# Expert activations of a PEER layer: 256-column products in column halves of two banks, or 512-column products whose halves VectorE adds

## The chip, the cores and the metric

The kernel runs on one core of one Trainium2 chip, in one launch. The metric is the device time of one execution in microseconds. It was run three times: 3028.65, 3031.52 and 3033.86 us, so the median is 3031.52 us. All data is fp32; the large matrix products are made of fp32r products of a high and a low part of each operand.

## The reference

The program is two transformer blocks on a batch of 256 tokens with 2048 features. The change lies in the last part of the second block, a PEER layer: product keys choose 16 of 16384 experts for each of 8 heads and each token, and the layer gives the gated sum of the chosen experts' outputs.

```python
def peer_ffn(x, w_q, keys, u, v):
    q = (xt @ w_q).reshape(T, PEER_HEADS, 2, PEER_KEY_DIM // 2)
    scores = jnp.einsum('thpd,pnd->thpn', q, keys)
    s_top, i_top = lax.top_k(scores, PEER_TOPK)
    ...
    s_fin, pos = lax.top_k(cand, PEER_TOPK)
    idx = jnp.take_along_axis(cand_idx, pos, axis=-1)
    gate = jax.nn.softmax(s_fin, axis=-1)
    ...
        ub = jnp.take(u, ib, axis=0)
        act = jax.nn.gelu(jnp.einsum('thkd,td->thk', ub, xb), approximate=False) * gb
        vb = jnp.take(v, ib, axis=0)
        return jnp.einsum('thk,thkd->td', act.astype(vb.dtype), vb)
```

## The kernel before, in words

The kernel does not gather experts. It streams all of `u` and `v` through the core, computes the activations of all 16384 experts for all 256 tokens, and multiplies them with a gate that is zero where the expert was not chosen.

The weights come as a stream of 1 MB slots (128 x 2048 fp32), two of them in flight. For each slot `SP` loads `raw`, ScalarE (ACT) rounds it to `whi` (line 1096), and VectorE (DVE) subtracts to get `wlo` (line 1769). TensorE (PE) may then run the slot's products. `whi` and `wlo` have two buffers each, so ACT may start on slot n+1 when PE has finished slot n-1, and PE starts slot n+1 when it has finished slot n and DVE has made that slot's `wlo`. The turned rows of `x` lie in `hT2` as a high part `hTh` and a low part `hTl` side by side, 256 columns each.

There are two ways to run a slot. `t_slot` (line 511) makes three products of 256 columns for each of 16 pieces k: `whi` by `hTh`, `whi` by `hTl`, `wlo` by `hTh`, all added up in one 256-column half of a bank, so two slots share a bank and only banks 0 and 1 are used. `t2_slot` (line 529) makes two products for each k: `whi` by both parts at once (512 columns, line 535) and `wlo` by `hTh` (256 columns, line 539). Its bank then holds two halves that must be added, and each slot needs a bank of its own. The phases `in_t`, `gn`, `in2_t` and `wq` run with `t2_slot`, and DVE adds the halves with one reduction of 128x512 into 128x256 (`evac_one`, line 1797).

The last four phases are `peer_u0`, `peer_v0`, `peer_u1`, `peer_v1`, 64 slots each; a half of the experts goes through `u`, then through `v`. In `peer_u0` and `peer_u1` every slot is a `t_slot`. After each second slot DVE multiplies the pair's 512 columns with a scale per token into `act_in` (`scale_acts`, line 2414) and thereby frees the bank; ACT then applies the GELU.

Beside the 64 slots of `peer_u0` other work runs, in an order that is written out by hand, slot by slot:

- In the first 28 slots (`EARLY`) DVE picks the top 16 keys and experts. In slots 0 to 2 that is `key_rows`, in slots 3 to 26 `choose` (two blocks of 12 slots). In each of these slots DVE first does `scale_acts` (even slots), then the `wlo` of the next slot, then the selection work.
- In the other 36 slots PE also builds the gates of the tokens from one-hot matrices (`token_gates`, line 1026), up to two groups of four products in a slot, which DVE (`weigh`, line 2512) and ACT (`keep_gates`, lines 1600 and 1602) carry off; DVE makes the one-hot matrices (`hot_rows`, lines 2499 and 2504).

At the end of `peer_u0` and of `peer_u1` PE has to wait for the last activations: DVE scales the last pair, ACT applies the GELU, DVE multiplies with the gate, and the result is split into `ghi` (ACT) and `glo` (DVE, line 2573) before the first product of `peer_v0` or `peer_v1` (line 1048) can start. Before `peer_u1` DVE adds the eight banks of `peer_v0` to the residual (`add_experts`, line 2567).

Of the kernel before, what the change touches and what calls it, by code (L numbers as in the profile page):

```python
# [28 lines left out]
ALU = mybir.AluOpType  # L29
# [6 lines left out]
P = 128  # L36
T = 256
# [42 lines left out]
CHOICES = ((0,), (1,), (2,), (3,), (4,), (5,), (6, 7), (8,), (9,), (10,), (11,), (12,))  # L80
EXP_AT = tuple(2 * PH - KEYS_BESIDE + len(CHOICES) * b + 7 for b in range(T // P))
SCALED_AT = {n: n // 2 - 1 for n in range(2, HALF, 2)}
FIRST_GATED = SCALED_AT[EARLY]

# [76 lines left out]
def fills_per_bank(name, n):  # L161

    if name in ("in_t", "gn", "in2_t", "wq"):
        return (n,) * 4
    if name in ("in_u", "merge", "nsa_out", "in2_m", "in2_n", "peer_u0", "peer_u1"):
        return (n, n, 0, 0)
    if name in ("in_n", "out1", "in2_v", "out2"):
        return (n // 2,) * 4
    if name == "pool_out":
        return (n,) * 4  # L170
    return (0,) * 4
# [11 lines left out]
def build_two_blocks(nc, x, stream, cmpw, params, stage1, mixw_in, fnw1, fnw, gates_dram, out):  # L183
# [6 lines left out]
    with ExitStack() as ctx:  # L190
# [71 lines left out]
        def s1(name):  # L262
# [99 lines left out]
            sem("x1_weighted"), sem("x2_back")  # L362
        gelu_done, rstd3_ready = sem("gelu_done"), sem("rstd3_ready")
        weights_ready, diagonal_ready, scale_turned, scale_ready, rstd2_ready = (
# [120 lines left out]
        def _(pe):  # L485
# [42 lines left out]

            def t2_slot(name, i, s, ready=None, lo_last=False, middle=None):

# [21 lines left out]
                else:  # L552
                    pe.wait_ge(raw_free[t], consumed(name, i, s))
                    for k in range(KC):
                        if ready is not None and k % 2 == 0:
                            ready(k)
                        if k == 0:
                            both(k)
                        low(k)
                        if k > 0:  # L560
                            last = both(k)
                        if k == KC // 2 and middle is not None:
                            middle()
                last.then_inc(slot_used[t], 1)

            def phase_t2(name, n, lo_last=False):
# [440 lines left out]
            for s in range(RING):  # L1007
                t_slot("peer_u0", 0, s, lambda k: key_scores(2 * PH - 2 + s) if s < 2 and k == KC // 2 else None)
            phase_t("peer_u0", 1, CHOOSE_G - 1)
            for s in range(RING):  # L1010
                t_slot("peer_u0", CHOOSE_G - 1, s, lambda k: turn_chosen() if s == RING - 1 and k == KC // 2 else None)
            pe.wait_ge(chosenT_copied, 1)
# [18 lines left out]
            for slot in range(EARLY, HALF):  # L1031
                groups = groups_of(slot)
                t_slot("peer_u0", *divmod(slot, RING), (lambda k: token_gates(groups, k)) if groups else None)

            def expert_values(half, i, first, last_group, slots=RING):
                name = f"peer_v{half}"
                for s in range(slots):
# [3 lines left out]
                    for b in ((1, 0) if first and s == 0 else (0, 1)):  # L1041
                        if first and s == 0 and b == 0:
                            for e in range(2):
                                pe.wait_ge(bank_free[e], B0[name][e])
# [19 lines left out]
            for half in range(2):  # L1064
                if half:
                    pe.wait_ge(v_read, 2)
                    phase_t("peer_u1")
                    pe.wait_ge(v_read, 8)
                else:
                    pe.wait_ge(g_kept, 4 + T // 4)  # L1070
                    pe.wait_ge(g_weighted, 4 + T // 4)
# [13 lines left out]
        def _(act):  # L1085
# [478 lines left out]
            def scaled_in(half, p):  # L1564

                i, b = divmod(p, 2)
                act.wait_ge(bank_free[b], B0[f"peer_u{half}"][b] + i + 1)
                return act_in[half]
# [167 lines left out]
        def _(dve):  # L1736
# [670 lines left out]


            def scale_acts(half, p):

                i, b = divmod(p, 2)
                dve.wait_ge(slot_used[1], multiplied(f"peer_u{half}", i, 2 * b + 1))
                dve.wait_ge(gelu_done, HALF // 2 * half + p + 1)
                V.tensor_tensor(act_in[half].rearrange("p (j t) -> p j t", t=T), bank[b][:].rearrange("p (j t) -> p j t", t=T),
                                bc(token_scale[:].unsqueeze(1), [P, 2, T]), ALU.mult).then_inc(bank_free[b], 1)
# [59 lines left out]
            def early_slot(slot):  # L2475

                if slot in SCALED_AT:
                    scale_acts(0, SCALED_AT[slot])
# [50 lines left out]

            for slot in range(EARLY, HALF):  # L2530
                if slot in SCALED_AT:
                    scale_acts(0, SCALED_AT[slot])
# [8 lines left out]
                if slot in SCALED_AT:  # L2541
                    gate_made(SCALED_AT[slot], groups_of(slot).stop)
            scale_acts(0, HALF // 2 - 1)
            gate_made(HALF // 2 - 1, T // 4)

# [31 lines left out]
            for half in range(2):  # L2577
# [3 lines left out]
                else:  # L2581
                    split("peer_u1", 0, 0)
                    add_experts(0, v_read)
                    for slot in range(HALF):
                        if slot in SCALED_AT:
                            scale_acts(1, SCALED_AT[slot])
# [6 lines left out]
                        if SCALED_AT.get(slot, 0) >= 2 * LATE_G:  # L2593
                            gate_pair(SCALED_AT[slot])
                    scale_acts(1, HALF // 2 - 1)
                    gate_pair(HALF // 2 - 1)
# [146 lines left out]
```

## Time and profile before

| what | us |
|---|---|
| median of three runs (3028.65 to 3033.86) | 3031.52 |
| the profiled execution's own time | 3031.62 |
| its span, first to last instruction | 3029.8 |
| TensorE busy (18955 matmuls) | 2970.2 |
| TensorE weight loads busy | 2681.1 |
| VectorE busy | 1794.6 |
| ScalarE busy | 1262.3 |

In the span's time `wq` ends near 1513 us, `peer_u0` runs to 1943 us, `peer_v0` to 2297 us, `peer_u1` from 2299 to 2667 us, and `peer_v1` from 2670 us to the end. A matmul's duration in the profile holds its way through the array, so matmuls overlap: 256-column products last some 285 ns and follow each other every 120 ns. The pace of PE is therefore read from the starts of consecutive slots and not from durations. Back-to-back DVE instructions also overlap by some 0.08 us.

### The profile page before, as it was taken

Reading aid. Unit: us, or ns where it says so; the run is one execution under the profiler, and the core shown is the slowest. Engines: PE = TensorE matmul, PEld = TensorE weight load, DVE = VectorE, ACT = ScalarE, POOL = GpSimd, SP = SyncE. Lnnn points to the kernel's source line nnn. Section 1 sums busy time; section 2 is a strip of 40 time slices with the busy share of each in tenths; the row PEclk is TensorE's granted clock in tenths of the full one; section 3 lists DMA queues with packets and bytes.
Section 4 is the critical chain, followed back from the end, with each engine's and each line's share of the span. In section 5 each row is a group of like instructions: output and inputs, shape, how many; then the busy total and the mean of one; then the engine's idle time right before and its main releaser. Section 6 shows DMA issues by size and latency. Waiting matters only on the chain.

```text
span 3029.8 us, 46700 instructions
## 1 busy us (share of the span) xinstructions
PE 2970.2 (98%) x18955; PEld 2681.1 (88%) x18955; DVE 1794.6 (59%) x2498; ACT 1262.3 (42%) x1518; POOL 44.9 (1%) x63
## 2 busy tenths in 40 slices
PE   7999999999999999999999999999999999999998
PEld 6887899999998888778899999888889999988887
DVE  5555556553555656675999888644445454544444
ACT  4334444443344343444444444344443333344444
POOL 0000013000000000000000000000000000000000
PEclk9999999999999999999999999999999999999999
DMA  5555443334545554335555555555557655555554
GB/s 210 194 206 221 171 152 114 131 132 174 176 176 184 180 194 151 127 139 181 179 178 183 169 173 174 170 194 194 193 192 239 235 180 182 181 186 191 192 193 178
DMA packets 90220, 542.95 MB, mean 179 GB/s; under 512 B 9328, under 2 KB 25840, under 8 KB 26352
## 3 DMA queue, kind: packets, MB, share of 16 engines
q1 hardware_dynamic: 70992, 513.94, 48.1%
q10 hardware_dynamic: 19104, 27.27, 2.6%
q8 instruction: 88, 1.44, 0.2%
q14 instruction: 36, 0.29, 0.0%
HBM read 530.69 MB, written 10.49 MB: 179 GB/s over the span
## 4 chain that ended last, share of the span: by engine, by line
PE 91%; DVE 5%; ACT 3%; issue 1%; DMA 0%; ACTq 0%; SPq 0%; DVEq 0%
PE bank L522 34%; PE bank L1048 23%; PE bank L535 9%; PE bank L617 8%; PE bank L539 5%; PE bank L592 3%; DVE wlo L1769 2%; ACT whi L1096 2%; PE bank L790 2%; PE bank L1026 1%; PE bank L657 1%; PE bank L747 1%; DVE R L2504 0%; PE bank L732 0%; DVE hT L1759 0%
## 5 line engine op out<-in xcount | busy, mean ns | idle before, releaser
L1769 DVE TENSOR_TENSOR wlo<-raw,whi 128x2048 fp32r<-128x2048 f32 (+1 forms) x484 | 1103.8, 2281 | 1047.8 <-ACT whi L1096 1046.8
L1096 ACT ACTIVATE whi<-raw 128x2048 fp32r<-128x2048 f32 (+1 forms) x484 | 921.1, 1903 | 1328.4 <-PE bank L522 439.1
L522 PE MATMUL bank<-hT,whi 128*128 128x256 f32 x6400 | 1192.0, 287 | 2.4 <-DVE xres L2567 1.7
L522 PEld LDWEIGHTS bank<-hT,whi 128*128 128x128 f32 x6400 | 995.1, 192 | 5.8 <-issue 3.4
L522 PE MATMUL bank<-hT,wlo 128*128 128x256 f32 x3200 | 905.8, 283 | 0.0
L522 PEld LDWEIGHTS bank<-hT,wlo 128*128 128x128 f32 x3200 | 612.6, 191 | 0.0
L535 PE MATMUL bank<-hT,whi 128*128 128x512 f32 x1280 | 447.0, 398 | 2.3 <-DVE wlo L1769 2.3
L539 PE MATMUL bank<-hT,wlo 128*128 128x256 f32 x1280 | 345.5, 282 | 1.5 <-DVE wlo L1769 1.2
L535 PEld LDWEIGHTS bank<-hT,whi 128*128 128x128 f32 x1280 | 236.3, 188 | 55.7 <-issue 5.6
L1048 PE MATMUL bank<-whi,ghi 128*128 128x512 f32 x1016 | 273.1, 391 | 5.5 <-DVE glo L2573 5.5
L1048 PE MATMUL bank<-wlo,ghi 128*128 128x512 f32 x1016 | 272.6, 390 | 0.0
L1048 PE MATMUL bank<-whi,glo 128*128 128x512 f32 x1016 | 272.5, 390 | 0.0
L617 PE MATMUL bank<-whi,hT 128*128 128x512 f32 x768 | 242.4, 393 | 7.1 <-DVE wlo L1769 3.2
L539 PEld LDWEIGHTS bank<-hT,wlo 128*128 128x128 f32 x1280 | 240.8, 189 | 9.0 <-DVE wlo L1769 1.7
L1048 PEld LDWEIGHTS bank<-whi,ghi 128*128 128x128 f32 x1016 | 191.5, 189 | 45.4 <-issue 5.8
L1048 PEld LDWEIGHTS bank<-wlo,ghi 128*128 128x128 f32 x1016 | 191.3, 188 | 39.8
L1048 PEld LDWEIGHTS bank<-whi,glo 128*128 128x128 f32 x1016 | 191.3, 188 | 39.7
L617 PEld LDWEIGHTS bank<-whi,hT 128*128 128x128 f32 x768 | 145.0, 189 | 40.7 <-issue 9.1
L617 PE MATMUL bank<-wlo,hT 128*128 128x512 f32 x384 | 150.2, 391 | 0.0
L1026 PE MATMUL bank<-R 128*128 128x128 f32 x512 | 99.5, 276 | 1.8 <-DVE R L2504 1.3
L592 PE MATMUL bank<-whi,hT 128*128 128x512 f32 x256 | 85.2, 404 | 0.3 <-ACT R L1413 0.3
L617 PEld LDWEIGHTS bank<-wlo,hT 128*128 128x128 f32 x384 | 72.6, 189 | 14.6
(338 smaller groups left out, 2030.8 us busy)
## 6 DMA issues: line engine op xcount, KB each, us to landing
raw<-stream SPq DMA_DIRECT2D x484, 1024.0 KB, 4.8
R<-cmpw ACTq DMA_DIRECT2D x8, 1024.0 KB, 5.6
gates_dram<-R ACTq DMA_DIRECT2D x64, 128.0 KB, 4.9
R<-gates_dram ACTq DMA_DIRECT2D x16, 512.0 KB, 5.4
xres<-x SPq DMA_DIRECT2D x2, 1024.0 KB, 5.9
R<-mixw ACTq DMA_DIRECT2D x1, 1024.0 KB, 6.6
R<-fnw ACTq DMA_DIRECT2D x1, 1024.0 KB, 5.7
raw<-fnw SPq DMA_DIRECT2D x1, 1024.0 KB, 4.8
```

The source lines that it names most:

```text
L522: last = mm(bank[b][:, t * T:(t + 1) * T], w[t][:, ks], x_[:, k, :], start=(at == 0 and n == 0), stop=(at == KC - 1 and n == 2))
L535: return mm(bank[s][:], whi[t][:, k * P:(k + 1) * P], hT2[:, k, :, :].rearrange("p a t -> p (a t)"), start=(k == 0), stop=(k == KC - 1))
L539: mm(bank[s][:, 0:T], wlo[t][:, k * P:(k + 1) * P], hTh[:, k, :], start=False, stop=False)
L592: last = mm(bank[b][:], x_[:, k, ts_], w[t][:, kk * 512:(kk + 1) * 512], start=(k == 0 and n == 0), stop=(k == KC - 1 and n == 2))
L617: last = mm(bank[2 * h + b][:], x_[:, k, ts_], w[t][:, kk * 512:(kk + 1) * 512], start=(k == 0 and n == 0), stop=(k == KC - 1 and n == 2))
L657: last = mm(bank[6 + v][0:NC4, 0:CH], kb[v][:, l, :], cw[n % 2][:, ll * CH:(ll + 1) * CH], start=(l == 0), stop=(l == CB - 1))
L747: last = mm(o, vN1[:, br, k, kv * DH:(kv + 1) * DH], PT[:, a, j * P:(j + 1) * P], start=False, stop=(j == 2 * nb - 1))
L790: last = mm(bank[s][:, e * T:(e + 1) * T], w[t][:, ks], y[:, k, :], start=(k == 0 and m == 0), stop=(k == 7 and m == 2))
L1026: last = mm(bank[4 + m % 4][:, c * P:(c + 1) * P], second_hot[:, at, :], first_hot[:, at, :], start=True, stop=True)
L1048: last = mm(bank[4 * b + c][:], x_[:, t, ts_], w[t][:, c * 512:(c + 1) * 512], start=(first and s == 0 and n == 0), stop=(last_group and s ...
L1096: A(whi[t][:, 0:w], raw[t][:, 0:w], ACT.Copy).then_inc(hi_ready[t], 1)
L1769: V.tensor_tensor(wlo[t][:, 0:w], raw[t][:, 0:w], whi[t][:, 0:w].bitcast(F32), ALU.subtract).then_inc(raw_free[t], 1)
```

## The change

The slots of `peer_u0` and `peer_u1` become `t2_slot`s: 32 products instead of 48, each slot in its own bank, four banks in turn. `t2_slot` gets the argument `between`, so that the products of the key scores, the turned choices and the gates keep their places. DVE gets a new step, `sum_acts`: one reduction for each slot that adds the two halves of the slot's bank into its half of `act_in` and frees the bank, followed by a wait for this instruction's own end. `scale_acts` now multiplies `act_in` in place, and signals ACT with a semaphore of its own. `peer_u1` starts slot s when `add_experts` has read s+1 banks; before, it started when two had been read. The core of the diff:

```diff
+SUMMED = ("peer_u0", "peer_u1")
...
-    if name in ("in_t", "gn", "in2_t", "wq"):
+    if name in ("in_t", "gn", "in2_t", "wq") or name in SUMMED:
         return (n,) * 4
...
-            def t2_slot(name, i, s, ready=None, lo_last=False, middle=None):
+            def t2_slot(name, i, s, ready=None, lo_last=False, middle=None, between=None):
...
+                        if k < KC - 1 and between is not None:
+                            between(k)
                 last.then_inc(slot_used[t], 1)
+                if between is not None:
+                    between(KC - 1)
...
-            phase_t("peer_u0", 1, CHOOSE_G - 1)
+            with pe.Fori(1, CHOOSE_G - 1) as i:
+                for s in range(RING):
+                    t2_slot("peer_u0", i, s)
...
-                t_slot("peer_u0", *divmod(slot, RING), (lambda k: token_gates(groups, k)) if groups else None)
+                t2_slot("peer_u0", *divmod(slot, RING), between=(lambda k: token_gates(groups, k)) if groups else None)
...
-                    pe.wait_ge(v_read, 2)
-                    phase_t("peer_u1")
+                    for s in range(RING):
+                        pe.wait_ge(v_read, s + 1)
+                        t2_slot("peer_u1", 0, s)
+                    with pe.Fori(1, G0["peer_u1"][1]) as i:
+                        for s in range(RING):
+                            t2_slot("peer_u1", i, s)
...
-                act.wait_ge(bank_free[b], B0[f"peer_u{half}"][b] + i + 1)
+                if f"peer_u{half}" in SUMMED:
+                    act.wait_ge(acts_scaled, HALF // 2 * (half if len(SUMMED) == 2 else 0) + p + 1)
...
+            def sum_acts(half, n):
+
+                if f"peer_u{half}" in SUMMED:
+                    i, s = divmod(n, RING)
+                    dve.wait_ge(slot_used[s % 2], multiplied(f"peer_u{half}", i, s))
+                    if n % 2 == 0:
+                        dve.wait_ge(gelu_done, HALF // 2 * half + n // 2 + 1)
+                    last = V.tensor_reduce(act_in[half][:, n % 2 * T:n % 2 * T + T], bank[s][:].rearrange("p (a t) -> p t a", a=2),
+                                           AX.X, ALU.add)
+                    last.then_inc(bank_free[s], 1)
+                    dve.wait_ge(bank_free[s], B0[f"peer_u{half}"][s] + i + 1)
+
             def scale_acts(half, p):
 
                 i, b = divmod(p, 2)
+                if f"peer_u{half}" in SUMMED:
+                    pair = act_in[half].rearrange("p (j t) -> p j t", t=T)
+                    V.tensor_tensor(pair, pair, bc(token_scale[:].unsqueeze(1), [P, 2, T]), ALU.mult).then_inc(acts_scaled, 1)
+                    return
...
             def early_slot(slot):
 
+                if slot > 0:
+                    sum_acts(0, slot - 1)
                 if slot in SCALED_AT:
                     scale_acts(0, SCALED_AT[slot])
...
+            sum_acts(0, HALF - 1)
             scale_acts(0, HALF // 2 - 1)
```

VectorE in two slots of the selection work of `peer_u0` (`wlo` is the split of the next slot, MAX, MAX_INDEX and MATCH_REPLACE are the selection), before:

```order
L2414 TENSOR_TENSOR R<-bank,token_scale 128x512 [waits gelu_done,slot_used1,dve_step]
L1769 TENSOR_TENSOR wlo<-raw,whi 128x2048 [waits hi_ready1]
L2394 MAX R<-R 128x8 x2
...
L2405 MAX_INDEX R<-R 128x8
L1769 TENSOR_TENSOR wlo<-raw,whi 128x2048 [waits hi_ready0,dve_step]
L2394 MAX R<-R 128x8
```

and the same two slots now:

```order
L2430 TENSOR_REDUCE R<-bank 128x256 [waits slot_used1,dve_step]
L2440 TENSOR_TENSOR R<-R,token_scale 128x512 [waits bank_free3]
L1783 TENSOR_TENSOR wlo<-raw,whi 128x2048 [waits hi_ready1]
L2416 MAX R<-R 128x8 x2
...
L2419 MAX_INDEX R<-R 128x8
L2430 TENSOR_REDUCE R<-bank 128x256 [waits gelu_done,slot_used0,dve_step]
L1783 TENSOR_TENSOR wlo<-raw,whi 128x2048 [waits hi_ready0,bank_free0]
L2416 MAX R<-R 128x8
```

Each slot has one reduction more, ahead of the next slot's `wlo`, and the instruction behind it waits for the reduction's own end (`bank_free`).

VectorE at the end of `peer_u1`, before (L2550 multiplies with the gate, L2573 makes `glo`):

```order
L2414 TENSOR_TENSOR R<-bank,token_scale 128x512 [waits gelu_done,slot_used1]
L2550 TENSOR_TENSOR R<-R 128x64x8 [waits gelu_done]
L2573 TENSOR_TENSOR glo<-R,ghi 128x256 [waits acts_high0]
```

and now:

```order
L2430 TENSOR_REDUCE R<-bank 128x256 [waits slot_used1]
L2440 TENSOR_TENSOR R<-R,token_scale 128x512 [waits bank_free3]
L2584 TENSOR_TENSOR R<-R 128x64x8 [waits gelu_done]
L2607 TENSOR_TENSOR glo<-R,ghi 128x256 [waits acts_high0]
```

The reduction of the last slot stands in the chain that the first product of `peer_v1` waits for.

## Rows read from the trace of the kernel before

**Rows 1.** The page: busy time, and the chain that ended last.
```profile
PE 2970.2 (98%) x18955; PEld 2681.1 (88%) x18955; DVE 1794.6 (59%) x2498; ACT 1262.3 (42%) x1518; POOL 44.9 (1%) x63
...
PE 91%; DVE 5%; ACT 3%; issue 1%; DMA 0%; ACTq 0%; SPq 0%; DVEq 0%
```

**Rows 2.** ACT's line 1096 in `peer_u1`, then in `in_t`: ns min/median/max, first and last start.
```profile
L1096 ACT ACTIVATE whi<-raw x17: 1917/1917/1917, 2362.3 to 2454.5; 128x2048 fp32r<-128x2048 f32 x17
...
L1096 ACT ACTIVATE whi<-raw x18: 1917/1918/1918, 100.9 to 196.8; 128x2048 fp32r<-128x2048 f32 x18
```

**Rows 3.** ACT's timeline, end of `wq`: start us, us, instruction, idle before and releaser.
```profile
1506.84 1.92 ACT L1096 ACTIVATE whi<-raw 128x2048 fp32r<-128x2048 f32 x1 [1.86 <-PE bank L535]
1512.86 1.92 ACT L1096 ACTIVATE whi<-raw 128x2048 fp32r<-128x2048 f32 x1 [1.86 <-PE bank L535]
1519.04 1.92 ACT L1096 ACTIVATE whi<-raw 128x2048 fp32r<-128x2048 f32 x1 [1.95 <-PE bank L522]
```

**Rows 4.** DVE's groups, 1425 to 2680 us: count, busy us, mean ns, idle before.
```profile
L2414 DVE TENSOR_TENSOR R<-bank,token_scale 128x512 f32<-128x512 f32 x64 | 44.1, 690 | 44.5 <-PE bank L522 44.0
...
L1797 DVE TENSOR_REDUCE R<-bank 128x256 f32<-128x512 f32 x16 | 11.0, 685 | 0.0
```

**Rows 5.** DVE's timeline in the selection work of `peer_u0`.
```profile
1549.70 0.69 DVE L2414 TENSOR_TENSOR R<-bank,token_scale 128x512 f32<-128x512 f32 x1
1550.31 2.28 DVE L1769 TENSOR_TENSOR wlo<-raw,whi 128x2048 fp32r<-128x2048 f32 x1
...
1646.19 2.28 DVE L2447 TENSOR_TENSOR R<-R 128x2048 f32<-128x2048 f32 x1
...
1648.51 2.29 DVE L1769 TENSOR_TENSOR wlo<-raw,whi 128x2048 fp32r<-128x2048 f32 x1
```

**Rows 6.** ACT's timeline in the same stretch.
```profile
1554.04 1.92 ACT L1096 ACTIVATE whi<-raw 128x2048 fp32r<-128x2048 f32 x1 [2.98 <-PE bank L522]
```

**Rows 7.** Busy time by stretch: us, PE, PEld, DVE, ACT, POOL, PEclk, DMA share, GB/s.
```profile
1538.70:1677.90 139.20, 139.20 (x1159) 138.82 (x1158) 130.44 (x206) 59.63 (x44) 0.00 (x0) 1.00 0.51 183
...
2304.00:2667.00 363.00, 363.00 (x3028) 363.00 (x3027) 185.11 (x134) 136.81 (x94) 0.00 (x0) 1.00 0.58 204
```

**Rows 8.** DVE's waits, 1538.7 to 1677.9 us: total us, times, longest.
```profile
DVE wlo L1769 <- ACT whi L1096: 5.9, 9, 1.3
```

**Rows 9.** All engines' waits, 1676 to 1945 us (the 36 slots with gates).
```profile
ACT R L1600 <- DVE R L2512: 136.0, 64, 4.9
DVE wlo L1769 <- ACT whi L1096: 37.2, 35, 1.6
...
DVE R L2512 <- PE bank L1026: 5.1, 7, 1.9
```

**Rows 10.** DVE's timeline, an even slot with gates, behind the scaling.
```profile
1917.68 2.29 DVE L1769 TENSOR_TENSOR wlo<-raw,whi 128x2048 fp32r<-128x2048 f32 x1 [0.68 <-ACT whi L1096]
```

**Rows 11.** PE's timeline, first products of `peer_v0` and `peer_v1`.
```profile
1945.75 1.62 PE L1048 MATMUL bank<-whi,ghi 128*128 128x512 f32 x3 [2.88 <-DVE glo L2573]
...
2670.10 1.16 PE L1048 MATMUL bank<-whi,ghi 128*128 128x512 f32 x4 [2.60 <-DVE glo L2573]
```

**Rows 12.** DVE's timeline, end of `peer_u1`.
```profile
2667.54 0.69 DVE L2414 TENSOR_TENSOR R<-bank,token_scale 128x512 f32<-128x512 f32 x1 [1.46 <-PE bank L522]
```

**Rows 13.** Busy time by stretch behind the two waits (columns as in rows 7).
```profile
1946.00:1953.00 7.00, 7.00 (x20) 5.49 (x21) 2.63 (x2) 0.95 (x2) 0.00 (x0) 0.60 0.60 234
1953.00:1960.00 7.00, 7.00 (x33) 5.79 (x32) 2.63 (x2) 2.45 (x3) 0.00 (x0) 1.00 0.18 34
...
2670.00:2677.00 7.00, 6.90 (x31) 5.75 (x32) 2.63 (x2) 2.42 (x3) 0.00 (x0) 1.00 0.40 142
```

**Rows 14.** Timelines of DVE and PE at the start of `peer_u1`.
```profile
2296.99 4.87 DVE L2567 TENSOR_TENSOR xres<-bank,xres 128x512 f32<-128x512 f32 x8 [1.12 <-PE bank L1048]
2301.78 2.28 DVE L1769 TENSOR_TENSOR wlo<-raw,whi 128x2048 fp32r<-128x2048 f32 x1
...
2298.61 0.50 PE L522 MATMUL bank<-hT,whi 128*128 128x256 f32 x2 [1.66 <-DVE xres L2567]
```

More of the change, by code:

```diff
@@ L362, in build_two_blocks @@
             sem("x1_weighted"), sem("x2_back")
-        gelu_done, rstd3_ready = sem("gelu_done"), sem("rstd3_ready")
+        gelu_done, rstd3_ready, acts_scaled = sem("gelu_done"), sem("rstd3_ready"), sem("acts_scaled")
         weights_ready, diagonal_ready, scale_turned, scale_ready, rstd2_ready = (
@@ L1007, in _ @@
             for s in range(RING):
-                t_slot("peer_u0", 0, s, lambda k: key_scores(2 * PH - 2 + s) if s < 2 and k == KC // 2 else None)
-            phase_t("peer_u0", 1, CHOOSE_G - 1)
+                t2_slot("peer_u0", 0, s, between=lambda k: key_scores(2 * PH - 2 + s) if s < 2 and k == KC // 2 else None)
+            with pe.Fori(1, CHOOSE_G - 1) as i:
+                for s in range(RING):
+                    t2_slot("peer_u0", i, s)
             for s in range(RING):
-                t_slot("peer_u0", CHOOSE_G - 1, s, lambda k: turn_chosen() if s == RING - 1 and k == KC // 2 else None)
+                t2_slot("peer_u0", CHOOSE_G - 1, s, between=lambda k: turn_chosen() if s == RING - 1 and k == KC // 2 else None)
             pe.wait_ge(chosenT_copied, 1)
@@ L1042, in expert_values @@
                         if first and s == 0 and b == 0:
-                            for e in range(2):
+                            for e in range(4 if f"peer_u{half}" in SUMMED else 2):
                                 pe.wait_ge(bank_free[e], B0[name][e])
@@ L1566, in scaled_in @@
                 i, b = divmod(p, 2)
-                act.wait_ge(bank_free[b], B0[f"peer_u{half}"][b] + i + 1)
+                if f"peer_u{half}" in SUMMED:
+                    act.wait_ge(acts_scaled, HALF // 2 * (half if len(SUMMED) == 2 else 0) + p + 1)
+                else:
+                    act.wait_ge(bank_free[b], B0[f"peer_u{half}"][b] + i + 1)
                 return act_in[half]
@@ L2530, in _ @@
             for slot in range(EARLY, HALF):
+                sum_acts(0, slot - 1)
                 if slot in SCALED_AT:
@@ L2584, in _ @@
                     for slot in range(HALF):
+                        if slot > 0:
+                            sum_acts(1, slot - 1)
                         if slot in SCALED_AT:
@@ L2594, in _ @@
                             gate_pair(SCALED_AT[slot])
+                    sum_acts(1, HALF - 1)
                     scale_acts(1, HALF // 2 - 1)
```

## The prediction, before the change was run

> **What bounds the kernel now.** I read the page first. PE is busy for 2970.2 us of the span and has 91% of the chain that ended last [rows 1], so a change pays only where it shortens a stretch that PE itself paces, and costs wherever it makes PE wait. A busy PE does not tell its pace, so next I read when slots follow each other. ACT starts the `whi` of slot n+1 when PE ends slot n-1, so its starts are the ends of PE's slots wherever the release is by PE. In `peer_u1` 17 starts span 92.2 us, which is 5.76 us for a `t_slot`; in `in_t` 18 starts span 95.9 us, which is 5.64 us for a `t2_slot` of the same size [rows 2]. Then I read who is near PE's pace: in the selection work of `peer_u0` DVE waits for only 5.9 us of 139.2 us [rows 7, 8], so it is nearly a second bound; in `peer_u1` it is busy for 185 of 363 us and far from one [rows 7]. In the 36 slots with gates DVE and ACT wait for each other more than for PE [rows 9]. So three stretches have to be costed apart.
>
> **PE's gain.** A slot without other products in it saves 5.76 - 5.64 = 0.12 us [rows 2]. The number of columns is the same (768 for each k); one product and one weight load fewer for each k is what is saved. Where other products interrupt the slot, the last slot of `wq` with its key scores took 6.02 us (1506.84 to 1512.86) and the first of `peer_u0`, with the same key scores, 6.18 us (1512.86 to 1519.04) [rows 3]: a saving of 0.16 us.
>
> The Trainium skill (TensorE: Matmul & The Clock Gate, section "Back-to-back issue gap") gives an isolated product a fixed cost of about 2.5 ns over its columns. By it 16 products fewer would save an estimated 0.04 us a slot and 5 us over 128 slots, a third of what the periods say. The two periods of this trace decide, and I use 0.12.
>
> **The price on DVE.** The same reduction, 128x512 from a bank into 128x256, runs in `wq` and takes 685 ns [rows 4]. What a 0.69 us instruction occupies is 0.61 us when the next may follow closely (1549.70 to 1550.31), but the next instruction now waits for its end, and such a follower starts 0.04 us after the end (1646.19 + 2.28 = 1648.47, next at 1648.51) [rows 5]. So a sum costs 0.73 us; 0.61 is the low end. The scaling keeps its 128x512 size and I keep its 0.69 us [rows 4], though it now reads `act_in`.
>
> **First 28 slots of `peer_u0`.** The 24 `choose` slots cover about 139.2 us, and DVE idles in them for 5.9 us [rows 7, 8]. 24 sums add 24 x 0.73 = 17.5 us. What covers them is that idle time and the lead that DVE has at the start: its split ended at 1550.31 + 2.28 = 1552.59 and PE needed it when its slot ended, at 1554.04, so some 1.5 us [rows 5, 6]. 17.5 - 5.9 - 1.5 = 10.1 us are left, and PE must wait for `wlo`: the bound moves from PE to DVE. In the four other slots gain and loss are about even. I take **+10**. Ends: with 0.61 us a sum, 14.6 - 5.9 - 1.5 = +7; if half of the idle time stays because the waits fall elsewhere, +13.
>
> **The 36 slots with gates.** If PE set the pace, 34 x 0.16 + 2 x 0.12 = 5.7 us would be saved. But ACT waits for DVE's `weigh` 64 times, 136.0 us, and DVE waits for ACT's `whi` 35 times, 37.2 us; only 7 waits of DVE, 5.1 us, end with PE [rows 9]. The two take turns in a chain that is about as slow as PE, so most of PE's gain turns into waiting. The 36 sums (26 us) mostly lie in the 37.2 us in which DVE waits for `whi` anyway: a sum stands just ahead of that wait, and even in a slot with scaling 0.68 us of it are left [rows 10] against 0.73. I take **-2**, with -5.7 and 0 as ends.
>
> **End of `peer_u0`.** PE waits 2.88 us for the chain scaling, GELU, gate, split [rows 11]. The last sum goes in front of it: **+0.75**, and the wait becomes some 3.6 us.
>
> **Start of `peer_u1`.** PE waits until two banks are added, 1.66 us, and starts at 2298.61; with one bank it starts 0.6 us earlier [rows 14]. But the second slot needs its `wlo`, whose split waits for all eight adds and ends at 2301.78 + 2.28 = 2304.06, while the first slot before ended at 2298.61 + 5.76 = 2304.37. So the early start brings 0.3 us at most: I take **-0.1**, since the first `t2_slot` must wait.
>
> **`peer_u1`.** 63 slots by 0.12 us: **-7.5**. Here DVE has about 2.8 us to spare in each slot [rows 7], and the sum runs while ACT makes `whi` (1.92 us), since both wait for the same end of a PE slot. Sum and scaling together, 0.73 + 0.61, still fit under it. Ends: -7 and, if the slots ran at the pace of interrupted ones, 63 x 0.16 = -10. The waits added by the four banks cost nothing: a bank is needed again four slots later.
>
> **End of `peer_u1`.** The scaling starts when PE ends, 2667.54 [rows 12], and PE waits 2.60 us [rows 11]. Again **+0.75**: 3.3 us.
>
> **The clock.** After the wait of 2.88 us the granted clock was 0.60 in the 7 us from 1946, and 20 products started against 33 in the next 7 us at 1.00: (33 - 20) x 7/33 = 2.8 us lost. After the wait of 2.60 us it was 1.00 [rows 11, 13]. In both places the wait becomes longer, and at the second it then exceeds the one behind which the clock fell. I take half of 2.8, **+1.5**, with 0 and +3 as ends.
> The Trainium skill (TensorE: Matmul & The Clock Gate, section "Part 1: The HAM clock gate") says the same of idleness: the clock is halved after an idle stretch and released by activity, and it varies from run to run where the stretch falls. The first place agrees with it, at 0.60.
>
> **Sum.** 10 - 2 + 0.75 - 0.1 - 7.5 + 0.75 + 1.5 = +3.4 us. The profiled execution took 3031.62 us, 0.1 us above the median of the three runs, so nothing is corrected: **3035.0 us**. About 0.2% (6 us) is what a measurement of this kernel can tell from no change, so this is no change, leaning to slower.
>
> **Rivals.**
> 1. The chain of DVE and ACT in the slots with gates pays for the sums. It decides in the 17 even slots, where scaling and sum both precede the split: if DVE comes late to its sum, or `whi` is ready earlier than now, the 0.68 us are not there and 17 x 0.73 = 12.4 us are added to the stage. For it: 0.68 is less than 0.73 [rows 10]. Against it: the sum waits for PE's slot, which in this stretch is mostly over by then. 3035.0 + 12.4 = 3047 us, slower. Chance 0.12.
> 2. The sums of the first 28 slots don't reach PE, because the selection work moves into gaps that I count as work. Then PE sets the pace through `peer_u0`: 28 x 0.12 = -3.4 instead of +10, and -5.7 instead of -2: 3035.0 - 17.1 = 3018 us, faster. Against it: 130.4 us of busy DVE and 5.9 us of waits are nearly all of 139.2 us [rows 7, 8]. Chance 0.05.
> 3. The wide products don't quicken these slots, because something else in them sets 5.76 us: PEld is busy for all 363 us [rows 7]. Then -7.5 and -2 vanish: 3044.5 us, slower. Against it: `in_t` and `wq` have the same stream, the same buffers and the shorter slots. Chance 0.03.
>    The page's fixed cost of 2.5 ns, named above, would end between: 0.04 in place of 0.12 us over 63 slots is 5 us more, an estimated 3040.
>
> **Chances and range.** My forecast's case has 0.80. Within it the early slots (+7 to +13) and the clock (0 to +3) leave about 0.14 for over +6 us and 0.02 for under -6 us. So slower 0.14 + 0.12 + 0.03 = 0.29, faster 0.02 + 0.05 = 0.07, within 0.2% 0.64. For the range I go down by the better ends of the slots with gates and of `peer_u1` and the low price of the sums, each in part, to 3027, and up by the high end of the early slots, no gain in the gate slots and the clock, +3 + 2 + 1.5, to 3041.5. That leaves out rivals 1 to 3, 0.20 together.
>
> **What would show it.** In the profile after: a `t2_slot` period of 5.64 us in `peer_u1`, and PE's wait in front of `peer_v1` at 3.3 us. In the selection work, new waits of PE for `wlo` of some 1 to 1.5 us in the slots with two rows of selection, DVE without waits, and slot 28 about 10 us later, counted from the end of `wq`. In the slots with gates, PE's waits in front of its gate products grow to a few us in total, and the stretch shrinks by 2 us or less. I am wrong if the early slots keep PE's pace, if the gate slots lengthen, or if the reduction takes clearly more than 0.69 us.

## The result, and the profile after

| | us |
|---|---|
| before, 22 runs: median (range) | 3030.60 (3027.89 to 3035.68) |
| after, 22 runs: median (range) | 3035.06 (3033.19 to 3041.08) |
| after / before | 1.0015, 95% interval 1.0008 to 1.0021 |
| predicted | 3035.0 (3027 to 3041.5) |

The change costs 4.5 us, 0.15%. That lies within the 0.2% called no change, though the interval leaves out a ratio of 1: a small loss is there. The profiled execution of after took 3041.08 us and is the slowest of the 22; `wq` ends in it at 1516.79 us where it ended at 1512.86 us before [rows 3], so 3.9 us of its excess arise ahead of the first changed slot. I therefore count every stage from its own start. The first 27 slots of `peer_u0` lie between two ACT starts; first ACT's timeline of after (start us, us, instruction, idle before and releaser):

```profile
1516.79 1.92 ACT L1107 ACTIVATE whi<-raw 128x2048 fp32r<-128x2048 f32 x1 [1.86 <-PE bank L536]
...
1683.54 1.92 ACT L1107 ACTIVATE whi<-raw 128x2048 fp32r<-128x2048 f32 x1 [2.40 <-PE bank L536]
```

and the end of the same stretch before, whose start stands in [rows 3]:

```profile
1669.73 1.92 ACT L1096 ACTIVATE whi<-raw 128x2048 fp32r<-128x2048 f32 x1 [3.33 <-PE bank L522]
```

So 166.75 us now, 156.87 us before: +9.9. The other boundaries are PE's waits. PE's timeline of after, the starts of `peer_v0`, `peer_u1` (its first two slots) and `peer_v1`, to be read against [rows 11, 14]:

```profile
1960.28 2.04 PE L1055 MATMUL bank<-whi,ghi 128*128 128x512 f32 x4 [3.77 <-DVE glo L2607]
...
2312.12 0.51 PE L536 MATMUL bank<-hT,whi 128*128 128x512 f32 x1 [0.78 <-DVE xres L2601]
...
2318.60 0.47 PE L536 MATMUL bank<-hT,whi 128*128 128x512 f32 x1 [0.65 <-DVE wlo L1783]
...
2677.89 1.15 PE L1055 MATMUL bank<-whi,ghi 128*128 128x512 f32 x4 [3.32 <-DVE glo L2607]
```

Laid end to end, the stages are (each from the two profiled executions; a stage runs from the start or wait named to the next):

| stage, us | before | after | difference | predicted |
|---|---|---|---|---|
| `peer_u0`, slots 0 to 26 | 156.87 | 166.75 | +9.9 | +10 |
| `peer_u0`, slots 27 to 63 | 273.14 | 272.98 | -0.2 | -2 |
| PE's wait before `peer_v0` | 2.88 | 3.77 | +0.9 | +0.75 |
| `peer_v0` | 351.20 | 351.06 | -0.1 | 0 |
| PE's wait before `peer_u1` | 1.66 | 0.78 | -0.9 | -0.1 |
| `peer_u1` | 368.89 | 362.44 | -6.5 | -7.5 |
| PE's wait before `peer_v1` | 2.60 | 3.32 | +0.7 | +0.75 |
| `peer_v1` and the rest | 359.73 | 361.37 | +1.6 | +1.5 |
| sum | | | +5.5 | +3.4 |

The busy times and the chain on the page of after, against [rows 1]:

```profile
PE 2965.5 (98%) x16907; PEld 2578.8 (85%) x16907; DVE 1880.3 (62%) x2626; ACT 1262.7 (42%) x1518; POOL 45.0 (1%) x63
...
PE 84%; DVE 11%; ACT 3%; issue 1%; DMA 0%; ACTq 0%; DVEq 0%; SPq 0%
```

128 x 16 = 2048 products fewer, and 128 DVE instructions more. PE's busy time hardly falls, as it is no measure of its pace. In the chain DVE goes from 5% to 11%.

**The selection work.** DVE's timeline of two slots in it, selection left out:

```profile
1549.67 0.69 DVE L2430 TENSOR_REDUCE R<-bank 128x256 f32<-128x512 f32 x1
1550.39 2.29 DVE L1783 TENSOR_TENSOR wlo<-raw,whi 128x2048 fp32r<-128x2048 f32 x1
...
1554.96 0.69 DVE L2430 TENSOR_REDUCE R<-bank 128x256 f32<-128x512 f32 x1
1555.69 0.69 DVE L2440 TENSOR_TENSOR R<-R,token_scale 128x512 f32<-128x512 f32 x1
1556.30 2.29 DVE L1783 TENSOR_TENSOR wlo<-raw,whi 128x2048 fp32r<-128x2048 f32 x1
```

and PE's, the first products of two slots that lie two slots apart:

```profile
1552.74 0.50 PE L536 MATMUL bank<-hT,whi 128*128 128x512 f32 x1 [1.25 <-DVE wlo L1783]
...
1565.77 0.51 PE L536 MATMUL bank<-hT,whi 128*128 128x512 f32 x1 [1.16 <-DVE wlo L1783]
```

A sum occupies 0.72 to 0.73 us of the queue (1549.67 to 1550.39, 1554.96 to 1555.69) and ends 0.03 us before its follower starts: the price of the prediction. The two slots between PE's lines take 13.03 us, where two `t_slot`s of 5.76 us took 11.52: 1.51 us more, both sums in full. The waits in the `choose` slots (us in total, times, longest):

```profile
PE bank L536 <- DVE wlo L1783: 10.6, 11, 1.3
```

and the busy time by stretch (us, PE, PEld, DVE, ACT, POOL, PEclk, DMA share, GB/s) of these slots and of the slots with gates, beside [rows 7]:

```profile
1542.00:1684.00 142.00, 131.13 (x730) 111.09 (x729) 139.12 (x215) 55.77 (x41) 0.00 (x0) 1.00 0.47 168
1684.00:1956.00 272.00, 268.01 (x1697) 238.90 (x1696) 248.39 (x498) 115.11 (x202) 0.00 (x0) 1.00 0.52 174
```

PE, without a gap there before, now waits 11 times for `wlo`, about 1 us each; no wait of DVE is listed any more, where 5.9 us stood [rows 8]. Where PE waits, the bound has moved from PE to DVE. That is not so in every slot: by PE's own starts slots 4 to 10 and 15 to 22 of `peer_u0`, in and around the sorting, take 98.5 us where 15 slots of 5.76 us took 86.4 (+12.1), and the other 12 slots of the stage take 68.2 us where 70.5 stood (-2.2).

**The slots with gates.** Waits from 1684 us on, against [rows 9]:

```profile
ACT R L1614 <- DVE R L2544: 136.1, 64, 4.8
DVE wlo L1783 <- ACT whi L1107: 15.3, 18, 1.1
...
PE bank L1033 <- DVE R L2536: 3.6, 10, 0.5
...
DVE R L2544 <- PE bank L1033: 2.9, 6, 1.3
```

DVE's wait for `whi` falls from 37.2 to 15.3 us and that for PE from 5.1 to 2.9 us: 24.1 us of waiting have taken in the 36 sums (36 x 0.73 = 26.3 us). ACT's wait for `weigh` is what it was (136.0), and so is the length of the stage.

The timelines show why. One slot with scaling, ACT and DVE, before:

```profile
1750.60 1.92 ACT L1096 ACTIVATE whi<-raw 128x2048 fp32r<-128x2048 f32 x1 [0.46 <-ACT R L1602]
1752.55 2.29 DVE L1769 TENSOR_TENSOR wlo<-raw,whi 128x2048 fp32r<-128x2048 f32 x1 [0.75 <-ACT whi L1096]
...
1758.56 1.90 ACT L1096 ACTIVATE whi<-raw 128x2048 fp32r<-128x2048 f32 x1
```

and after:

```profile
1764.28 1.92 ACT L1107 ACTIVATE whi<-raw 128x2048 fp32r<-128x2048 f32 x1 [0.46 <-ACT R L1616]
1766.23 2.29 DVE L1783 TENSOR_TENSOR wlo<-raw,whi 128x2048 fp32r<-128x2048 f32 x1
...
1770.28 0.30 DVE L2544 TENSOR_TENSOR R<-bank,R 128x144 f32<-128x144 f32 x1
1770.61 0.26 ACT L1614 ACTIVATE R<-bank 128x112 f32<-128x112 f32 x1 [1.30 <-DVE R L2544]
...
1772.24 1.90 ACT L1107 ACTIVATE whi<-raw 128x2048 fp32r<-128x2048 f32 x1
```

ACT makes `whi`, DVE makes `wlo` and, without a gap, the one-hot matrices and the second `weigh`, ACT carries the gates off and makes the next `whi`: a loop in which none of the waits shown ends with PE. It takes 7.96 us before and after, and in both `wlo` starts 1.95 us after `whi`; the sum only fills DVE's idle 0.75 us in front of `wlo`. In the whole stretch ACT's `whi` waits for PE twice. So quicker products do not shorten such a slot, and one sum does not lengthen it.

**`peer_u1`.** ACT's line for `whi`, 17 starts inside it (ns min/median/max, first and last start), against [rows 2]:

```profile
L1107 ACT ACTIVATE whi<-raw x17: 1917/1917/1922, 2375.4 to 2465.7; 128x2048 fp32r<-128x2048 f32 x17
```

90.3 us for 16 periods are 5.64 us a slot; 5.76 us before.

### The profile page after: what moved, and what is told of

It is laid out like the page before. It is cut to its first block, busy times and chain, and to the rows that moved or that the text cites. A ratio compares the mean times of both kernels' runs of the same rounds, so it can differ in the third digit from the quotient of the medians.

```text
span 3039.3 us, 42881 instructions
## 1 busy us (share of the span) xinstructions
PE 2965.5 (98%) x16907; PEld 2578.8 (85%) x16907; DVE 1880.3 (62%) x2626; ACT 1262.7 (42%) x1518; POOL 45.0 (1%) x63
## 4 chain that ended last, share of the span: by engine, by line
PE 84%; DVE 11%; ACT 3%; issue 1%; DMA 0%; ACTq 0%; DVEq 0%; SPq 0%
PE bank L1055 23%; PE bank L536 20%; PE bank L523 13%; PE bank L540 10%; PE bank L622 8%; DVE wlo L1783 4%; PE bank L597 3%; ACT whi L1107 2%; PE bank L795 2%; PE bank L662 1%; DVE R L2536 1%; PE bank L1033 1%; PE bank L752 1%; DVE R L2430 1%; DVE R L2531 0%
## 5 line engine op out<-in xcount | busy, mean ns | idle before, releaser
L536 PE MATMUL bank<-hT,whi 128*128 128x512 f32 x3328 | 1179.6, 398 | 14.7 <-DVE wlo L1783 13.3
L536 PEld LDWEIGHTS bank<-hT,whi 128*128 128x128 f32 x3328 | 617.8, 189 | 145.8 <-issue 13.2
L523 PE MATMUL bank<-hT,whi 128*128 128x256 f32 x2304 | 426.4, 287 | 0.8 <-DVE wlo L1783 0.8
L523 PEld LDWEIGHTS bank<-hT,whi 128*128 128x128 f32 x2304 | 361.0, 193 | 3.2 <-issue 1.3
L622 PE MATMUL bank<-whi,hT 128*128 128x512 f32 x768 | 243.2, 395 | 7.1 <-DVE wlo L1783 3.2
L2430 DVE TENSOR_REDUCE R<-bank 128x256 f32<-128x512 f32 x128 | 88.2, 689 | 64.7 <-PE bank L536 63.9
L1033 PEld LDWEIGHTS bank<-R 128*128 128x128 f32 x512 | 95.4, 189 | 17.0 <-issue 6.9
```

What stands on the lines that cost most here:

```text
L523: last = mm(bank[b][:, t * T:(t + 1) * T], w[t][:, ks], x_[:, k, :], start=(at == 0 and n == 0), stop=(at == KC - 1 and n == 2))
L536: return mm(bank[s][:], whi[t][:, k * P:(k + 1) * P], hT2[:, k, :, :].rearrange("p a t -> p (a t)"), start=(k == 0), stop=(k == KC - 1))
L622: last = mm(bank[2 * h + b][:], x_[:, k, ts_], w[t][:, kk * 512:(kk + 1) * 512], start=(k == 0 and n == 0), stop=(k == KC - 1 and n == 2))
L1033: last = mm(bank[4 + m % 4][:, c * P:(c + 1) * P], second_hot[:, at, :], first_hot[:, at, :], start=True, stop=True)
L2430: last = V.tensor_reduce(act_in[half][:, n % 2 * T:n % 2 * T + T], bank[s][:].rearrange("p (a t) -> p t a", a=2), AX.X, ALU.add)
```

## The experiments

Each variation is a small edit of the changed kernel. A stage named below is one of the table above, counted in the same way.

**1. Only `peer_u1`.** The slots of `peer_u0` go back to `t_slot` and the old scaling.

```diff
-SUMMED = ("peer_u0", "peer_u1")
+SUMMED = ("peer_u1",)
...
+            def u_slot(name, i, s, between=None):
+
+                (t2_slot if name in SUMMED else t_slot)(name, i, s, between=between)
...
-                    t2_slot("peer_u0", i, s)
+                    u_slot("peer_u0", i, s)
```

> Only peer_u1 runs with the wide products; peer_u0 is as before the change. Theory A (VectorE is the bound in the selection work of peer_u0, and that is where the change loses; in peer_u1 the sums are covered): -7.5 us in the slots of peer_u1, +0.75 in front of peer_v1, up to +1.5 for the clock there, so about -5.5 us (ratio 0.998) against the kernel before, and peer_u0 with its old slots of 5.76 us. Theory B (every sum costs a little, in all stages alike): half of what the whole change did, +2 us. Theory C (the loss is in the two waits in front of peer_v0 and peer_v1 and their clock): near 0.

Measured: 3024.68 us (11 runs) against 3031.35, ratio 0.9977 (0.9968 to 0.9986), -6.7 us. The table's lines of `peer_u0` are those of before (156.87 and 273.08), `peer_u1` takes 362.45. PE's timeline at the two boundaries:

```profile
1945.38 2.05 PE L1059 MATMUL bank<-whi,ghi 128*128 128x512 f32 x4 [2.88 <-DVE glo L2611]
...
2663.23 1.15 PE L1059 MATMUL bank<-whi,ghi 128*128 128x512 f32 x4 [3.32 <-DVE glo L2611]
```

The first wait has its old length, the second the new one. The gain of `peer_u1` is there by itself.

**2. Only `peer_u0`.** The mirror image.

```diff
-SUMMED = ("peer_u0", "peer_u1")
+SUMMED = ("peer_u0",)
...
-                    for s in range(RING):
-                        pe.wait_ge(v_read, s + 1)
-                        t2_slot("peer_u1", 0, s)
...
+                    pe.wait_ge(v_read, 2)
+                    phase_t("peer_u1")
```

> Only peer_u0 runs with the wide products; peer_u1 is as before the change. Theory A: +10 us in the first 28 slots, 0 in the 36 slots with gates, +0.75 in front of peer_v0: about +11 us (ratio 1.0035) against the kernel before. Theory B: +2 us. Theory C: near +2 us.

Measured: 3045.56 us (5 runs), ratio 1.0038 (1.0024 to 1.0052), +14.2 us by medians. Slots 0 to 26 take 166.56 us, those with gates 272.93, `peer_u1` 368.88. By stages the loss is 10.4 us: +9.7 in the selection work, -0.2 in the slots with gates, +0.9 in the wait. The profiled execution has 3.7 us more ahead of the first changed slot (`wq` ends at 1516.51 us), as after has, so the medians say more than the change does. With the first run the two medians add up to +7.5 us, 3 us more than after shows; the two intervals are wide enough for that.

**3. The wide products without those of the selection work.** Slots 0 to 27 use `t_slot`, the other 36 and `peer_u1` the change.

```diff
-                    t2_slot("peer_u0", i, s)
+                    t_slot("peer_u0", i, s)
...
-                if f"peer_u{half}" in SUMMED:
+                if half or n >= EARLY:
```

> The first 28 slots of peer_u0 keep the narrow products and shared banks, the 36 slots with gates and peer_u1 get the wide ones. Theory A: about 10 us less than the whole change, -5 us against the kernel before (ratio 0.998), and the 36 slots with gates take the same 267 us as before within 1 us. If the wide products are worth their 0.16 us a slot with gates, it is -10 us and the stretch shrinks by 5 us. Theory B: +3.5 us.

Measured: 3025.79 us (9 runs), ratio 0.9978 (0.9968 to 0.9988). Slots 0 to 26 are back at 156.85 us, and the slots with gates take 273.16 us with quicker products and sums; in run 1 they take 273.08 us with neither. So in the slots with gates the change as a whole, quicker products and sums together, brings and costs nothing. The time is that of run 1 within its noise.

**4. Every sum twice.**

```diff
-                    last = V.tensor_reduce(act_in[half][:, n % 2 * T:n % 2 * T + T], bank[s][:].rearrange("p (a t) -> p t a", a=2),
-                                           AX.X, ALU.add)
+                    for again in range(2):
+                        last = V.tensor_reduce(act_in[half][:, n % 2 * T:n % 2 * T + T],
+                                               bank[s][:].rearrange("p (a t) -> p t a", a=2), AX.X, ALU.add)
+                        if again == 0:
+                            step(last)
```

> The whole change, with each sum made twice (the second one after the end of the first, into the same place; the result is the same), which adds 0.73 us of VectorE to each of the 128 slots. Theory A: paid where VectorE is the bound, hidden elsewhere: +17 to +20 us in the first 28 slots, some 10 us in the 36 slots with gates (26 us more against about 11 us of waiting that the first sums left), 0 in peer_u1, and +0.75 in front of each of peer_v0 and peer_v1: 30 us over the change, 35 us over the kernel before. Theory B (paid in every slot): 128 x 0.73 = 93 us over the change.

Measured: 3067.62 us (4 runs), ratio 1.0116 (1.0100 to 1.0131): 32.6 us above after by medians. Its windows of the selection work and of the slots with gates, and its waits in the latter:

```profile
1542.00:1700.00 158.00, 135.29 (x733) 113.85 (x732) 154.29 (x238) 56.25 (x41) 0.00 (x0) 0.98 0.42 153
1702.00:1985.00 283.00, 271.18 (x1702) 239.29 (x1700) 272.81 (x535) 114.47 (x202) 0.00 (x0) 1.00 0.51 168
```

```profile
ACT R L1614 <- DVE R L2547: 146.3, 64, 5.8
...
DVE wlo L1783 <- ACT whi L1107: 2.2, 8, 0.4
...
DVE R L2547 <- PE bank L1033: 1.3, 2, 0.7
```

Slots 0 to 26 become 17.4 us longer than after (184.16), about the price of 24 sums (24 x 0.73 = 17.5): little is left there for a sum to hide in. The match is not exact, as two slots still take 5.64 us and the granted clock has fallen in part of the stretch (0.98 over the window). The slots with gates become 11.3 us longer (284.25). 36 more sums are 26.3 us; DVE's waits fall by another 13.1 and 1.6 us, and the difference, 11.6 us, is paid. By the starts of `whi` it is paid in the slots with scaling, about 0.6 us in each (8.57 us where 7.96 stood, for one), while the others keep their 7.4 us. `peer_u1` keeps 362.45 us under two sums a slot. Three stages, three covers: next to none, one that the first sum uses up, and one that holds two.

**5. The scaling on GpSimd.** DVE sums, without the wait for a sum's own end, and GpSimd scales the pair in `act_in`.

```diff
+                    nc.gpsimd.tensor_tensor(pair, pair, bc(token_scale[:].unsqueeze(1), [P, 2, T]), ALU.mult).then_inc(acts_scaled, 1)
...
-                    dve.wait_ge(bank_free[s], B0[f"peer_u{half}"][s] + i + 1)
...
-                    V.tensor_tensor(pair, pair, bc(token_scale[:].unsqueeze(1), [P, 2, T]), ALU.mult).then_inc(acts_scaled, 1)
```

> The whole change, with the scaling of every pair moved from VectorE to GpSimd and without the wait for a sum's own end. A sum then costs VectorE 0.61 us and the scaling nothing: 24 x (0.61 - 0.305) = 7.3 us more than before the change, against 5.9 us of idle time and 1.5 us of lead. Theory A (the loss in the selection work is VectorE's time): slots 0 to 26 of peer_u0 fall from 166.8 us to between 154 and 157, which is PE's pace again; the waits in front of peer_v0 and peer_v1 become 0.5 us longer, since GpSimd took 1301 ns for 512 columns where VectorE takes 690; about 3024 to 3027 us in all. Theory D (the loss is not VectorE's time but something that the four banks or the 512-column products bring to these slots): it stays near 166 us and the total near 3036. A third outcome: GpSimd slows VectorE's instructions, then their mean times rise.

Measured: 3041.10 us (6 runs) against 3030.04, ratio 1.0036 (1.0024 to 1.0048). It is slower than after, so the times of both theories missed; the third outcome came, slower instructions of VectorE. Slots 0 to 26 save 2.5 us (164.26), but the slots with gates lose 5.5 (278.48) and the two boundary waits 0.6 and 0.7 (4.38 and 4.00). (The start of `whi` between the two stages follows a GELU here and not the end of PE's slot; by PE's own starts the first stage is 0.7 us shorter and the second as much longer.) In the selection work DVE still idles for only 2.9 us in front of its splits. One place there, DVE and GpSimd:

```profile
1588.52 2.28 DVE L1796 TENSOR_TENSOR wlo<-raw,whi 128x2048 fp32r<-128x2048 f32 x1
1590.71 3.38 DVE L2482 TENSOR_TENSOR R<-R,par 128x2048 f32<-128x2048 f32 x1
...
1588.74 3.20 POOL L1753 TENSOR_TENSOR R<-R,token_scale 128x512 f32<-128x512 f32 x1 [9.48 <-DVE R L2443]
```

one in the slots with gates:

```profile
1759.43 1.29 POOL L1753 TENSOR_TENSOR R<-R,token_scale 128x512 f32<-128x512 f32 x1 [14.58 <-DVE R L2443]
...
1760.04 2.83 DVE L1796 TENSOR_TENSOR wlo<-raw,whi 128x2048 fp32r<-128x2048 f32 x1 [0.75 <-ACT whi L1111]
```

and the group of L2482 before:

```profile
L2442 DVE TENSOR_TENSOR R<-R,par 128x2048 f32<-128x2048 f32 x4 | 9.1, 2284 | 0.0
```

In both places the engine that starts first keeps its length, 2.28 us for the split and 1.29 us for the scaling, and the other's instruction is longer: the scaling takes 3.20 us and ends 1.14 us after the split, then the product behind it takes 3.38 in place of 2.28 us; the split takes 2.83 in place of 2.29 us and ends 2.15 us after the scaling. The Trainium skill (GPSIMD Engine Reference, section "8. Key points") says that the two engines share their SBUF interfaces and contend when VectorE's instruction reads two SBUF inputs; these lengths agree. In the slots with gates 17 of the 37 splits take 2.80 to 2.91 us, 9.5 us more in all, and the split is a step of the loop of ACT and DVE; for the scaling itself ACT waits once there, 4.1 us. So the contention is enough for what these slots lose.

**6. The values of `peer_v` first (on run 1).** The first slot of `peer_v0` and `peer_v1` needs only the first pair of activations. ACT and DVE now prepare that pair before they scale, sum and pass the last one.

```diff
-            sum_acts(0, HALF - 1)
-            scale_acts(0, HALF // 2 - 1)
-            gate_made(HALF // 2 - 1, T // 4)
...
-                    sum_acts(1, HALF - 1)
-                    scale_acts(1, HALF // 2 - 1)
-                    gate_pair(HALF // 2 - 1)
                 name = f"peer_v{half}"
                 for s in range(RING):
+                    if s == 1:
+                        sum_acts(half, HALF - 1)
+                        scale_acts(half, HALF // 2 - 1)
                     if s:
                         split(name, 0, s)
+                    if s == 1 and half:
+                        gate_pair(HALF // 2 - 1)
+                    elif s == 1:
+                        gate_made(HALF // 2 - 1, T // 4)
                     low_acts(half, 0, s)
```

> Wide products in peer_u1 alone, and the split of the first values' activations (which needs no result of the last pair) is put ahead of the last pair's scaling and GELU on ScalarE and VectorE, for both halves; the split of the next weights comes ahead of the GELU. If the waits in front of peer_v0 and peer_v1 are only a matter of this order, 2.88 and 3.32 us shrink to below 0.5 us each and the clock no longer falls behind them: 3024.7 - 5.5 - about 3 = 3016 us. If the next slots of peer_v then come late, some of it returns as waits for wlo; if the chain's latency cannot be hidden, the time stays near 3024.

Measured: 3016.76 us (5 runs), ratio 0.9957 (0.9944 to 0.9971), -13.3 us. PE's timeline at `peer_v0`; then at `peer_v1`, where the last product of `peer_u1` is followed without a wait:

```profile
1944.52 1.16 PE L1059 MATMUL bank<-whi,ghi 128*128 128x512 f32 x4 [0.89 <-DVE glo L2610]
...
2655.77 0.40 PE L536 MATMUL bank<-hT,whi 128*128 128x512 f32 x1
2656.01 1.07 PE L1059 MATMUL bank<-whi,ghi 128*128 128x512 f32 x4
```

The windows behind both places, against [rows 13]:

```profile
1944.50:1951.50 7.00, 6.98 (x31) 5.82 (x32) 3.71 (x4) 3.16 (x4) 0.00 (x0) 1.00 0.75 254
2656.00:2663.00 7.00, 7.00 (x31) 5.54 (x30) 4.62 (x5) 4.04 (x4) 0.00 (x0) 1.00 0.58 192
```

2.0 and 3.3 us of waits are gone, and at the first place the clock's 2.9 us with them (`peer_v0` 348.41 us, 351.30 in run 1). The waits were a matter of the order of two queues, not of the data.

**7. And half of the adds later (on run 6).** The split of the second slot of `peer_u1` moves between the fourth and the fifth bank of `add_experts`.

```diff
-                    add_experts(0, v_read)
+                    add_experts(0, v_read, range(4))
+                    split("peer_u1", 0, 1)
+                    add_experts(0, v_read, range(4, 8))
```

> As the run before it, and in front of peer_u1 VectorE adds four banks, then splits the second slot's weights, then adds the other four. Theory: the second slot of peer_u1 waits for its wlo behind all eight adds, so the early start on one bank (0.88 us less wait) brought nothing; with the split moved up that wait of 0.75 us goes: 0.7 us less than the run before it. If the wait was for something else: no difference.

Measured: 3015.39 us (5 runs), ratio 0.9950 (0.9936 to 0.9963); the interval overlaps that of run 6. DVE's timeline at the start of `peer_u1`:

```profile
2290.80 2.48 DVE L2604 TENSOR_TENSOR xres<-bank,xres 128x512 f32<-128x512 f32 x4 [1.12 <-PE bank L1059]
2293.20 2.28 DVE L1789 TENSOR_TENSOR wlo<-raw,whi 128x2048 fp32r<-128x2048 f32 x1
2295.40 2.48 DVE L2604 TENSOR_TENSOR xres<-bank,xres 128x512 f32<-128x512 f32 x4
```

PE's wait for `wlo` in its second slot, 0.65 us in after and 0.56 in run 6, is not there any more, and `peer_u1` takes 361.57 us, 0.88 less than in run 6. This is the quickest version of all by its median; it keeps the change's `peer_u1` and the old `peer_u0`.

**8. One row of selection in a slot.** Three of the twelve `choose` slots of a block sort two rows of candidates; here they sort one, so three of a block's eight rows stay unsorted. Sums, wide products and the four banks stay in all slots.

```diff
-                    step(top16([(cand[:, b, h, :], finv[:, b, h, :], fini[:, b, h, :]) for h in ROWS_AT[n - 1]], step))
+                    step(top16([(cand[:, b, h, :], finv[:, b, h, :], fini[:, b, h, :]) for h in ROWS_AT[n - 1][0:1]], step))
```

> The whole change, with part of the selection left out: each of the five sorting steps of a block sorts one row of candidates even where it should sort two, so three of eight rows of each block stay unsorted. In a slot with two rows VectorE's work falls from 6.37 to 4.54 us, 6 x 1.83 = 11 us in all; PE, ScalarE, the four banks and the sums stay as in the change. Theory A (VectorE's time sets these slots): slots 0 to 26 of peer_u0 fall from 166.8 to about 155 us, below the 156.9 us of the kernel before, because PE then sets its new pace of 5.65 us; the 36 slots with gates keep 273 us. Theory D (something about the four banks or the wide products slows these slots): they stay near 166 us.

Measured: 3024.69 us (6 runs) against 3031.47, ratio 0.9978 (0.9964 to 0.9991). Slots 0 to 26 take 155.80 us: 1.1 us less than before, 10.95 less than after. The waits in them:

```profile
PE bank L536 <- DVE wlo L1783: 2.0, 3, 0.9
```

Where six slots lose a row, DVE makes `wlo` nearly in time (10.6 us of such waits in after), and the 27 slots with their sums are quicker than the old ones. So the sums cost time because DVE's queue is full in the slots with two rows, and neither the four banks nor the wide products slow these slots.

## Why the prediction was right

The total came out within 0.1 us of the median. Part of that is luck: the forecast was counted from 3031.62 us, while the 22 runs put the kernel before at 3030.60, so the shift of the medians is +4.5 us, where +3.4 was summed; against the stages of the profiled execution, +5.5, the sum was 2 us short, and the runs themselves spread over 8 us.

- **PE's gain, 0.12 us a slot.** The period is 5.64 us as read from `in_t`, and run 1 has the gain alone. Rival 3 falls. The fixed cost of about 2.5 ns for a product in the Trainium skill (TensorE: Matmul & The Clock Gate, section "Back-to-back issue gap") would have given an estimated 0.04 us; 0.12 us over 16 products are 7 ns for each product dropped, so the measurement decides against that reading.
- **The price of a sum, 0.73 us.** Right to 0.01 us, as the timeline shows, with the 0.03 us behind the wait for its own end in it.
- **First 28 slots, +10.** Measured +9.9. Run 4 shows the slope (+17.4 for one sum more), run 8 that the fullest slots of DVE's selection are the cause, run 3 that the loss goes when these slots stay as they were. Rival 2 falls. The working was coarser than the stage, though: it set DVE's idle time against all 24 sums together and gave none of their slots PE's gain. The profile shows +12.1 in 15 slots and -2.2 in the other 12; that this comes so near +10 is in part luck.
- **Slots with gates, -2.** This is the step that failed, by size: -0.2 was measured, at its end of 0. "If PE set the pace" was the wrong start for any gain: with quicker products (run 3) and without (run 1) the stage takes 273.1 us. DVE and ACT, taking turns, pace it: the timelines show their loop closed without PE, at 7.96 us before and after, and more work of DVE lengthens it just where it no longer fits in front of `wlo` (run 4). No run made the loop itself shorter. Rival 1 falls: the cover, 0.68 [rows 10] or 0.75 us, held for one sum.
- **The ends of `peer_u0` and `peer_u1`, +0.75 each.** +0.9 and +0.7.
- **Start and body of `peer_u1`, -7.6 together.** Measured -0.9 and -6.5, -7.3 together. The prediction's split of it was off: PE does start 0.9 us earlier, but stands 0.65 us in the second slot for the `wlo` behind the eight adds, as its own working said. Run 7 gets that time.
- **The clock, +1.5.** After, windows behind the two boundary waits:

```profile
1960.00:1967.00 7.00, 6.72 (x18) 5.34 (x19) 2.77 (x3) 1.49 (x2) 0.00 (x0) 0.58 0.49 179
2680.00:2687.00 7.00, 7.00 (x26) 5.61 (x26) 1.45 (x2) 1.69 (x1) 0.00 (x0) 0.80 0.43 150
2687.00:2694.00 7.00, 7.00 (x33) 5.80 (x32) 3.93 (x3) 2.75 (x4) 0.00 (x0) 1.00 0.44 150
```

The first place lost its clock before and after alike. At the second, where it stood at 1.00 before, it is 0.80, and the stage is 1.6 us longer. Taking half of the full loss was a fair guess for something that does not happen every time: behind the same 3.32 us, run 1 shows 1.00 and 359.72 us, run 3 361.35 us. (A share such as 0.80 is the mean of a stretch that lay partly at 1.2 and partly at 2.4 GHz.)

## What to carry to other kernels

Cost a trade between two engines stage by stage, by who paces the stage: the same pair (one product in three less on PE, 0.73 us more on DVE) gained 6.5 us where PE is alone at its limit, nothing where two other engines take turns, and lost 9.9 us where DVE has next to no idle time. Then apply it only where it pays: half of the change is 6.7 us quicker than before where the whole is 4.5 us slower. And before a wait at a stage boundary is priced, ask whether what the waiting engine needs first is also what its supplier makes first; two such orders turned round were worth as much again as the change's better half.

## What was not expected of the hardware

- In run 5 GpSimd and VectorE held each other up, the later one until the earlier one had ended: a 128x512 product of GpSimd that took 1.29 us when it started first took 3.20 us behind a split of VectorE, and VectorE's 128x2048 instructions took 2.83 and 3.38 us behind a product of GpSimd, in place of 2.28 to 2.29. A mean over such a group (2.83 us for L2482 in run 5) mixes undisturbed instructions of 2.28 us with held-up ones of 3.38.
- The clock fell behind PE's waits of 2.88 and 3.77 us at `peer_v0` in the profiled executions, behind 3.32 us at `peer_v1` in three (after, runs 3 and 8) and not in a fourth (run 1), and not behind 0.89 us; where the boundary wait went, 2.9 us of slower products behind it went too, more than the 2.0 us of the wait.
